# Moving two gate groups' operand sums ahead in VectorE's program, with a separate buffer for one of them

**Trace summary.** One profiled execution on the slowest core, in us unless ns is written; L12 is line 12 of the kernel. 1 busy time (PEld: TensorE's weight loads), 2 busy tenths in 40 slices (PEclk: granted clock), 3 DMA queues, 4 the chain that ended last, 5 costly groups with the idle time before them and its releaser, 6 DMA issues.

```text
span 980.7 us, 12406 instructions
## 1 busy us (share of the span) xinstructions
PE 959.9 (98%) x4996; PEld 589.6 (60%) x4996; DVE 675.8 (69%) x1232; ACT 219.1 (22%) x432; POOL 30.4 (3%) x40
## 2 busy tenths in 40 slices
PE   6999999999999999999999999999999999899998
PEld 4944445664555448999844459447854444469543
DVE  5675951235577877975899853788966967675666
ACT  4313321213332133322200011101011321334200
POOL 3000000000000700000000000000000000000000
PEclk9999999999999999999999999999999999999999
DMA  9451731335236524444445434424233434231631
GB/s 317 155 193 42 280 128 43 135 123 172 87 98 192 151 99 172 172 172 143 163 181 181 179 121 151 173 87 172 87 128 130 171 125 145 91 112 45 207 136 43
DMA packets 54424, 139.74 MB, mean 142 GB/s; under 512 B 2864, under 2 KB 6208, under 8 KB 54368
## 3 DMA queue, kind: packets, MB, share of 16 engines
q1 hardware_dynamic: 52448, 134.56, 39.2%
q0 software_dynamic: 1712, 4.32, 1.9%
q10 hardware_dynamic: 208, 0.08, 0.0%
HBM read 137.90 MB, written 1.05 MB: 142 GB/s over the span
## 4 chain that ended last, share of the span: by engine, by line
PE 87%; DVE 7%; DMA 3%; ACT 2%; issue 1%; SPq 0%; DVEq 0%; ACTq 0%
PE pair L1855 40%; PE pair L1936 15%; PE pair L1940 11%; PE pair L2173 6%; DVE arena L904 4%; PE turned L1800 3%; DMA ring<-in_w_in 3%; PE score L2173 3%; PE turned L2173 1%; PE score L2268 1%; PE score L2021 1%; PE score L2330 1%; PE score L2070 1%; PE score L2020 1%; PE score L2343 1%
## 5 line engine op out<-in xcount | busy, mean ns | idle before, releaser
L1855 PE MATMUL pair<-ring,hT 128*128 128x512 f32 (+2 forms) x704 | 298.7, 579 | 0.0
L1855 PEld LDWEIGHTS pair<-ring,hT 128*128 128x128 f32 x704 | 131.7, 191 | 143.6 <-issue 139.8
L904 DVE TENSOR_TENSOR arena<-arena 128x256 f32<-128x256 f32 (+7 forms) x324 | 199.7, 631 | 13.2 <-PE score L2173 4.1
L1855 PE MATMUL pair<-hT,ring 128*128 128x128 f32 (+2 forms) x464 | 76.4, 324 | 0.2 <-ACT hT L587 0.2
L1855 PEld LDWEIGHTS pair<-hT,ring 128*128 128x128 f32 (+1 forms) x464 | 66.0, 188 | 9.0 <-issue 1.3
L904 DVE TENSOR_TENSOR arena<-ring 128x2048 f32<-128x2048 f32 (+1 forms) x35 | 63.1, 1804 | 9.4 <-DMA ring<-in_w_in 5.7
L904 DVE TENSOR_TENSOR arena<-pair,arena 128x512 f32<-128x512 f32 x51 | 35.3, 691 | 48.9 <-PE pair L1940 26.8
L1159 DVE CUSTOM_DVE_ANT_0 arena<-score,masks 128x256 f32<-128x256 f32 (+2 forms) x40 | 18.0, 451 | 71.0 <-PE score L2021 46.6
L1936 PE MATMUL pair<-arena 128*128 128x128 f32 x544 | 64.0, 276 | 0.0
L558 ACT ACTIVATE arena<-turned 128x512 f32<-128x512 f32 (+2 forms) x66 | 32.7, 536 | 136.3 <-PE turned L1800 136.3
L1855 PE MATMUL pair<-ring,arena 128*128 128x512 f32 (+1 forms) x160 | 63.0, 550 | 0.0
(11 more groups left out here) (216 smaller groups left out, 962.7 us busy)
## 6 DMA issues: line engine op xcount, KB each, us to landing
ring<-in_w_in SPq DMA_DIRECT2D x33, 2048.0 KB, 8.4
ring<-in_w_up SPq DMA_DIRECT2D x8, 2048.0 KB, 8.7
ring<-in_w_down SPq DMA_DIRECT2D x8, 2048.0 KB, 7.9
ring<-in_w_o SPq DMA_DIRECT2D x4, 2048.0 KB, 8.0
ring<-in_w_mem_kv SPq DMA_DIRECT2D x2, 2048.0 KB, 7.8
ring<-in_w_glu SPq DMA_DIRECT2D x2, 2048.0 KB, 7.9
ring<-in_w_ssm_out SPq DMA_DIRECT2D x2, 2048.0 KB, 8.5
ring<-in_w_ukv SPq DMA_DIRECT2D x4, 512.0 KB, 3.6
```

The source lines that it names most:

```text
L904: return dve.tensor_tensor(o, a, b, op)
L1855: ins = pe.matmul(o_, s, m, start=a, stop=b)
```

**Starting point.**

| what | value |
|---|---|
| median of 3 runs | 984.46 us (984.36 to 988.92) |
| profiled execution, its own time | 982.63 us |
| its span | 980.7 us |
| TensorE busy (PE) | 959.9 us, 98% |
| VectorE busy (DVE) | 675.8 us, 69% |
| ScalarE busy (ACT) | 219.1 us, 22% |
| chain that ended last | PE 87%, DVE 7%, DMA 3%, ACT 2%, issue 1% |
| granted TensorE clock | 1.0 of full speed |

**Reference program.**

```python
h = rms_norm_2(x, norm_w[layer])
proj = h @ w_in[layer].astype(f32)
u_s, z_s, q, k, v, z_a, r_s, r_a = jnp.split(proj, offsets, axis=-1)
y_s = s5_branch(u_s, ..., w_glu[layer])       # g * sigmoid(g @ w_glu)
y_s = (y_s * jax.nn.silu(z_s)) @ w_ssm_out[layer]
...
y_a = dilated_attention(q, k, v)
y_a = (y_a * jax.nn.silu(z_a)) @ w_attn_out[layer]
m = jax.nn.sigmoid(r_s) * y_s + jax.nn.sigmoid(r_a) * y_a
x = x + m @ w_o[layer]
```

**Change tried.**

`T1` and the row sums of the next groups change their places in VectorE's program, and T3 and T4 of RA move as well. T1 of RA is written to the space of `sig_glu` in place of `m_tok`. The row sums of GLU go into space that the last transposes of the dilated attention's keys read from, hence a wait for them (`T_DQK`). The value of `T_M` stays what it was.

```diff
-T_M = T_B + 4 + 12 + 24 + 4
+T_DQK = T_B + 4 + 12
+T_M = T_DQK + 24 + 4
...
-        tail_t2 = {RS: m_tok, RA: m_tok, GLU: m_tok, ...}
+        tail_t2 = {RS: m_tok, RA: sig_glu, GLU: m_tok, ...}
...
             group_t4(RS)
             group_z(RS)
+            group_t1(RA)
+            dve.wait_ge(sem("turned_ready"), T_DQK)
+            group_rows(GLU)
             rs4, ra4, glu4 = by_tokens(rsig), by_tokens(asig), by_channels(sig_glu)
             group_middle(RS, rs4[1], rs4[3])
-            group_t1(RA)
+            group_t3(RA)
             group_last(RS, rs4[2])
...
                 if s == 0:
-                    group_t3(RA)
                     group_t2(RA)
-                    group_rows(GLU)
+                    group_t4(RA)
                 if s == 1:
-                    group_t4(RA)
                     group_z(RA)
                     group_v(RA)
                     group_c22(RA, ra4[3])
                     group_t1(GLU)
...
             turn_dqk(5)
+            assert n_unit["turned"] == T_DQK, n_unit
             for q in (3, 6, 4):
                 group_multiply(RS, q)
```

More of the change, by code:

```diff
@@ L374, in build @@
         tail_q1, tail_q5 = arena[:, 7680:8192], arena[:, 16384:16896]
-        tail_t2 = {RS: m_tok, RA: m_tok, GLU: m_tok, SO: arena[:, work_at:work_at + 2048], WP: arena[:, work_at + 4096:work_at + 6144]}
+        tail_t2 = {RS: m_tok, RA: sig_glu, GLU: m_tok, SO: arena[:, work_at:work_at + 2048], WP: arena[:, work_at + 4096:work_at + 6144]}
         rows_raw = arena[:, work_at + 6144:work_at + 8192]
```

**Effect.** Change in run time: +0.35%.

| | before | changed |
|---|---|---|
| median of 19 runs each | 984.9 us (983.73 to 988.92) | 988.03 us (985.77 to 991.65) |
| ratio to before | | 1.0035, 95% interval 1.0026 to 1.0044 |
| profiled execution, its own time / span | 982.63 / 980.7 us | 988.28 / 986.4 us |
| TensorE, VectorE, ScalarE busy | 959.9, 675.8, 219.1 us | 964.8, 675.9, 219.1 us |
| granted TensorE clock over the span | 1.0 | 0.994 |

The changed kernel is slower by 3.4 us (0.0035 times 984.9; the interval gives 2.6 to 4.3). VectorE does the same amount of work in both; only its order changed.

The account below looks back on a forecast made before the run. TensorE was taken to bound the kernel, waiting for VectorE where scores must be read before their bank is rewritten. Cost 5.1 us less 2.55 given back made 2.5 us more, 984.46 to 987.0 us, range 984.0 to 991.0.

Parts of the forecast that it names:

- The first read of scores moves by 5.16 us: Behind VectorE's wait: row sums and T3 precede the read, moving it from 832.70 to about 837.9; cost 5.1 us.
- The first product of the attention gate also waits: On TensorE: this product waits for the block out of PSUM, but within the second score product's delay.
- the over 3 us that the prediction named: New TensorE gaps of over 2 and 3 us, named as possibly lowering its granted clock or delaying later waits.
- Given back are 1.7 us in the next step of the attention: Behind the first pair of heads: next read starts 1.7 us sooner, cutting TensorE's wait of 2.03 by about 1.7.
- 0.85 us in the step after it: One step later: T4, 2.29 us, is gone from VectorE, so TensorE's wait of 0.85 vanishes.
- the sum of 2.5 us: Whole kernel: 5.1 us cost less 2.55 us given back, taking 984.46 to 987.0 us.
- a lower granted clock behind the gaps: High-side risk on TensorE: new gaps of over 2 and 3 us might lower its granted clock; no price given.
- The strongest way to not slower: VectorE's idle 5.77 us takes T1 and row sums (5.16); read stays at 832.7, only gains of 2.5 remain: 981.9 us.

**Why the prediction was right in direction and range, and which term it lacked.**

The prediction said 987.0 us, 984.0 to 991.0; measured were 988.03 us and 1.0035 times before (1.0026 to 1.0044), 3.4 us more against a forecast of 2.5.

**The main cause.** In the change, T1, the first weight sum of the attention gate's group, stands at the point where VectorE has nothing to do, but still begins with the wait for the previous group's block product Q6, though its new buffer no longer needs that wait. So VectorE idles 5.81 us (5.77 before), and only then does T1, then the glu's row sums (2.87 us) and T3, another weight sum (2.29 us), ahead of the first read of the attention's scores, for which TensorE waits. The read came 5.22 us later. With that one wait taken away and everything else of the change kept, the kernel took 981.46 us, 0.9970 times before (0.9960 to 0.9981): the same change turned from 3.4 us slower to 3.0 us faster.

**The first read of scores moves by 5.16 us and the second score product with it, a cost of 5.1 us.** Right: the read moved by 5.22 us and the product started 5.26 us later.

**The first product of the attention gate also waits, but within that delay.** Right on the order of waits: TensorE waited 2.43 us ahead of the first half of that product and 1.69 ahead of the scores, where before it waited only 0.49. The second gap is shorter than the over 3 us that the prediction named, as the first half itself took 3.55 us instead of 1.98. What the gaps do to the clock was no term of the sum.

**Given back are 1.7 us in the next step of the attention, where T4 (the last weight sum) must await the gate group's Q2, and 0.85 us in the step after it.** Right: T4 waited 1.32 us for Q2, TensorE's wait for the next read of scores fell from 2.03 to 0.41 us, and that of 0.85 vanished. In the kernel with T1 freed these gains stood alone: -2.55 us in the trace, 1.63 in the first step and 0.92 in the second. That their sum is the forecast one to the hundredth is chance.

**The step that failed: the sum of 2.5 us had no term for the slow clock.** The prediction named a lower granted clock behind the gaps only as a risk on the high side, without a price. In the two profiled executions of the changed kernel the mean granted clock from 827 to 847 us was 0.83 and 0.74, against 1.00 before, and matmuls of 1.98 us took 3.08 to 3.78. Where TensorE then waited anyway the loss was hidden; where it did not, it was paid: 1.10 + 0.54 = 1.6 us in one execution (5.26 + 1.6 - 1.62 - 0.85 = 4.4 us of delay two steps later; the trace shows 4.35) and 2.7 in the other by the same count. With TensorE kept busy in both gaps by products that nobody reads, the clock stayed at 1.00, the delay two steps later was 2.80 us against 5.39 for the changed kernel measured beside it, and the time was 1.0024 times before, against 1.0041. The Trainium skill, in the page "TensorE: Matmul & The Clock Gate", section "The HAM clock gate", says that idleness gates the array's clock down to half and activity releases it; these traces agree: matmuls of 1.98 us took up to 3.78 behind gaps of 2.4 us and more, and 1.98 again where the gaps were filled. How much of it a mean execution pays is open: the intervals of 1.0024 (1.0013 to 1.0035) and 1.0041 (1.0025 to 1.0056) overlap, and both profiled executions had a granted clock of 0.994 over the span, where 14 of the 29 timed executions of the changed kernel had 0.998. That the 0.9 us between 2.5 and 3.4 is this term is therefore likely and not shown.

**The strongest way to not slower: T1 passes before Q6 ends, 981.9 us.** That did not happen in the change, as the wait held T1. The kernel with the wait taken away did just this and took 981.46 us, so the price was right.

**What to carry to other kernels.**

When a buffer is made private so that work can start earlier, the wait that guarded the shared buffer has to go too; otherwise the work moves in program order and not in time, and on an in-order engine all that stands behind the wait is put in front of what others need. Look in the helper, not at its call: here the wait was inside a function that the diff did not touch. Price a gap on TensorE twice: its length, and the slow matmuls that may follow it (1.6 and 2.7 us in the two traces here), as far as no later wait hides them.

**What the runs showed of the hardware that was not expected.**

- One gap cost no less than two. With only the glu's row sums put back behind the first two heads, the late read held TensorE up 2.36 us instead of 5.26, yet the kernel took 988.83 us, 1.0047 times before (1.0031 to 1.0064), against 1.0035 (1.0026 to 1.0044) for the change: the single gap of 2.86 us was followed by 2.9 us of slow-clock loss with nothing to hide it. With T3 put back instead, a slow first half of 3.52 us ran mostly while the read was awaited, only 0.5 us of it was paid, and the kernel took 985.36 us.
- The slow stretch is not the same in every execution: two profiled executions of the changed kernel had mean clocks of 0.83 and 0.74 from 827 to 847 us. Near 125 us, behind a wait of 1.5 us among transposes and in code that the change does not touch, transposes and matmuls took 1.24 and 3.60 us in the trace of before, 1.75 and 4.67 in that of after. These 1.58 us, less 0.3 us that the latter was ahead, are the 1.28 us by which the rest of the trace was shifted. Behind the single wait of 2.03 us that TensorE has one step later, in the kernel before and with the row sums put back, matmuls kept their 1.98 us in both traces.
- A float32 product of 128 by 128 by 512 left two records and took about 0.9 us (five products in 4.56 us, seven in 6.17).
